# The router's input of a mixer: fifteen tiles turned by VectorE from rows read back in quarters, one tile still transposed by TensorE

## The chip, the cores and the metric

One core of one Trainium2 chip runs the whole program in one launch. The metric is the device time of that launch in microseconds (us), the median of several executions. The engines are named as in the profile: PE is TensorE (matmuls), PEld its weight loads, DVE is VectorE, ACT ScalarE, POOL GpSimd, SP the engine that here issues the plain DMAs.

## What is computed

One encoder layer over 2048 tokens of width 1024 in float32: a mixer (gated linear attention beside sliding-window attention) and then a mixture of experts, each added to the stream.

```python
h = x + token_mixer(rms_norm(x, norm1_w), ...)            # (2048, 1024)
u2 = rms_norm(h, norm2_w)                                 # h * rstd(h) * norm2_w
gp = softmax(u2 @ w_group + b_group)                      # 4 groups, the best one is taken
el = (u2 @ w_router + b_router).reshape(T, 4, 8)          # 8 experts in each group, top 2 taken
y  = h + sum over the 2 experts of gate * ((silu(u2 @ w_gate[e]) * (u2 @ w_up[e])) @ w_down[e])
out = rms_norm(y, final_norm_w)
```

The change touches only how the product of `u2` with the 4 + 32 = 36 router columns gets its left side with the 1024 features on partitions. The factor rstd(h) is one number per token and is put on the 36 results afterwards (L731), so the matmul needs only h transposed, times `norm2_w`.

## The kernel before

**Tiles and stages.** The 2048 tokens are 16 tiles of 128 (`NT = 16`). The first half of the program, the mixer, is a software pipeline of 18 iterations, i = 0 to 17 (`NT + 1`). Iterations 0, 1, 16 and 17 are written out, 2 to 15 are a loop over pairs. Every engine runs its own step function (`pe_iter`, `act_iter`, `dve_iter`, `pool_iter`, `sp_iter`) in a fixed order, and they meet at semaphores. Behind the mixer come the routing (places of the tokens in the experts' lists) and a loop over 32 experts.

**What iteration i does.** It projects tile i, finishes attention and output projection of tile i-1 and adds it to x, and routes tile i-2. On PE the order is: `qk` (32 matmuls of the input projection, L303), **eight transposes of h of tile i-2 (`u2Ta`, `u2Tb`, L292)**, `att` (L351), `dS` (L362), `v` (8 matmuls of 512 columns, L297), **router (8 matmuls, L377)**, the transposes of the softmax (`pTp`, `pTc`, L292 from g_t and sc), the sum of the router's two halves (L389), `g`, `og`, `ob`, `kv`, `mixAT`, `qb`, `wo` (L325), `s` (L471) and `keT`. The trace shows an fp32 matmul as two records and a transpose as one.

**The order of DVE** in iteration i around the change: softmax normalisation of tile i-1 (L676), a copy (L683), bias of `qk` (L685), **the two copies of the transposed h out of PSUM into `u2T`, times `norm2` (L691)**, `normalise_h` (L655, h times rstd, in place), the masked copies of `att` (L703), the two state updates (L710, L717), bias of `v` (L724), and much later the sums `h = x + wo` of tile i-1 (L794, counted by `h_ready`).

**The queue of SP** (`sp_iter`) in iteration i, in this order, each behind its wait: load x of tile i+1 (L243) and its transposed copy (L246), store the normalised h of tile i-2 as `v2` (L249), load x of tile i into the h buffer (L254), and, once `h_ready` says that tile i-1 is summed, store h of tile i-1 to DRAM (L257). SP waits in order, so what stands behind a wait is late when the wait is.

**PSUM.** The jobs of `JOBS` take the eight banks in turn (job k uses bank k modulo 8); `bank_free` waits for the reader of the job that had the bank before. `runs` says which job runs in which iteration.

**The first loads** (`loads`): weights and constants in one fixed order on SP; the output projection, the router weights `w_r` and their biases come last, counted by `w_out_loaded` (7 DMAs, `W_OUT`), which PE waits for at the first `wo` in iteration 1.

Of the kernel before, what the change touches and what calls it, by code (L numbers as in the profile page):

```python
# [20 lines left out]
ALU = mybir.AluOpType  # L21
# [3 lines left out]
P = 128  # L25
SEQ, D = 2048, 1024
NT = SEQ // P
KD = D // P
CHUNK = 64
EPS = 1e-6  # L30
HA, DK, DV, LOWRANK = 4, 64, 128, 16
HB, HD = 8, 64
WK = P + CHUNK
QKA, VA = HA * DK, HA * DV
# [8 lines left out]
NG, EPG = 4, 8  # L43
# [17 lines left out]
def wait(eng, sem, n):  # L61

    if not (isinstance(n, int) and n <= 0):
        eng.wait_ge(sem, n)
# [53 lines left out]
def mixer(nc, sem, bank, A, C, scratch, ctx):  # L118


    def sb(name, shape, dt=F32):
        return ctx.enter_context(nc.sbuf_tensor(name, shape, dt))

    w_in = sb("w_in_sb", [P, KD, IN_W])
    w_out = sb("w_out_sb", [P, KD, D])
    b_tm = sb("b_tm", [P, C_LR + 2 * HD + LOWRANK])
    b_fm = sb("b_fm", [P, 9])
    norm1 = sb("norm1_sb", [P, KD])
    gnorm = sb("gnorm_sb", [P, DV])
    w_a2 = sb("w_a2_sb", [LOWRANK + 1, QKA])  # L130
    sinks = sb("sinks_sb", [P, HB])
    w_r = sb("w_r_sb", [P, KD, NR])
    b_r = sb("b_r_sb", [P, NR])
    alibi = sb("alibi", [P, HB, WK])
    within = sb("within", [P, QKA])
# [37 lines left out]
    pTp = sb("pTp", [P, 4, P])  # L173
    pTc = sb("pTc", [P, HB, P])
    halves = sb("halves", [P, P])
    ident, norm2, logits = C["ident"], C["norm2"], C["logits"]
    m_, nm, sums, esink, den, rden = (sm[:, n, :] for n in range(6))

    b_tm_vb = b_tm[:, C_LR:C_LR + 2 * HD + LOWRANK]

    def loads(sp):

        sp.dma_start(x[:, :], A["x"][0:P, :]).then_inc(sem("x_loaded"), 16)
        sp.dma_start(xT[:, :, :], A["x_t"][0]).then_inc(sem("xT_loaded"), 16)
        for lo, hi in ((0, C_V), (C_V, C_G), (C_G, C_LR), (C_LR, IN_W)):
            for dst, src, end in ((S_KB, C_KB, IN_W), (S_LR, C_LR, C_QB), (S_QB, C_QB, C_KB)) if lo == C_LR else ((lo, lo, hi),):
                sp.dma_start(w_in[:, :, dst:dst + end - src], A["w_in"][0, :, src:end].rearrange("(k p) n -> p k n", p=P))\
                    .then_inc(sem("w_qb_loaded" if src == C_QB else f"w_in_loaded{lo}"), 16)
            if lo == C_QK:
                sp.dma_start(b_fm[:, :], A["b_fm"]).then_inc(sem("b_qk_loaded"), 16)  # L190
            if lo == C_V:
                sp.wait_ge(sem("ss1_ready"), 1)
                sp.dma_start(x[:, :], A["x"][P:2 * P, :]).then_inc(sem("x_loaded"), 16)
                sp.wait_ge(sem("uT_ready"), 2)
                sp.dma_start(xT[:, :, :], A["x_t"][1]).then_inc(sem("xT_loaded"), 16)
            if lo == C_G:
                for dst, src in [(b_tm[:, C_V:C_LR], A["b_in"][0:1, C_V:C_LR].to_broadcast([P, C_LR - C_V])),
                                 (b_tm_vb[:, 0:2 * HD], A["b_in"][0:1, C_VB:IN_W].to_broadcast([P, 2 * HD])),
                                 (b_tm_vb[:, 2 * HD:], A["b_in"][0:1, C_LR:C_QB].to_broadcast([P, LOWRANK])),
                                 (within[:, :], A["c_within"]), (w_a2[:, :], A["w_a2"])]:  # L200
                    sp.dma_start(dst, src).then_inc(sem("consts"), 16)
        for dst, src in [(sinks[:, :], A["swa_sinks"].to_broadcast([P, HB])),
                         (gnorm[:, :], A["gla_norm_w"].to_broadcast([P, DV])),
                         (causal[:, :], A["c_causal"]),
                         (alibi[:, :, :], A["c_alibi"])]:
            sp.dma_start(dst, src).then_inc(sem("late_consts"), 16)
        sp.dma_start(w_out[:, 0:HA, :], A["w_out"][0, 0:VA, :].rearrange("(k p) n -> p k n", p=P)).then_inc(sem("w_out_loaded"), 16)
        for gg in range(2):
            rows = A["w_out"][0, VA + gg * 4 * HD:VA + (gg + 1) * 4 * HD, :]
            sp.dma_start(w_out[gg * HD:(gg + 1) * HD, HA:KD, :], rows.rearrange("(c p) n -> p c n", p=HD)).then_inc(sem("w_out_loaded"), 16)  # L210
        sp.dma_start(w_r[:, :, 0:NG], A["w_group"][0].rearrange("(k p) n -> p k n", p=P)).then_inc(sem("w_out_loaded"), 16)
        sp.dma_start(w_r[:, :, NG:NR], A["w_router"][0].rearrange("(k p) n -> p k n", p=P)).then_inc(sem("w_out_loaded"), 16)
        sp.dma_start(b_r[:, 0:NG], A["b_group"].to_broadcast([P, NG])).then_inc(sem("w_out_loaded"), 16)
        sp.dma_start(b_r[:, NG:NR], A["b_router"].to_broadcast([P, NE])).then_inc(sem("w_out_loaded"), 16)

# [12 lines left out]
        for b in range(SPARE // P):  # L228
            sp.dma_start(spare[b], src).then_inc(sem("spare_cleared"), 16)

    FIRST, CONSTS, LATE, W_OUT = 6 * 16, 5 * 16, 4 * 16, 7 * 16

    rider = (sem("first_consts"), FIRST)

    def tile_rows(ap, t):
        return ap[t * P:(t + 1) * P, :] if isinstance(t, int) else ap[bass.ds(t * P, P), :]

    def sp_iter(sp, i, par):

        if not isinstance(i, int) or 1 <= i < NT - 1:  # L240
            wait_apart(sp, rider, (sem("ss1_ready"), i + 1))
            nxt = i + 1 if isinstance(i, int) else (i + 1) & (NT - 1)
            sp.dma_start(x[:, :], tile_rows(A["x"], nxt)).then_inc(sem("x_loaded"), 16)  # L243
            wait_apart(sp, rider, (sem("uT_ready"), 2 * i + 2))
            src = A["x_t"][nxt] if isinstance(nxt, int) else A["x_t"][bass.ds(nxt, 1)].rearrange("o p k q -> p (o k) q")
            sp.dma_start(xT[:, :, :], src).then_inc(sem("xT_loaded"), 16)  # L246
        if not isinstance(i, int) or i >= 2:
            wait_apart(sp, rider, (sem("v2_ready"), i - 1))
            sp.dma_start(tile_rows(scratch["v2"], i - 2), h[:, par, :]).then_inc(sem("v2_stored"), 16)  # L249
        if not isinstance(i, int) or i < NT:  # L250
            if isinstance(i, int) and i == 1:
                clear_spare(sp)
            wait_apart(sp, rider, (sem("v2_stored"), 16 * (i - 1)))
            sp.dma_start(h[:, par, :], tile_rows(A["x"], i)).then_inc(sem("xr_loaded"), 16)  # L254
        if not isinstance(i, int) or 1 <= i <= NT:
            wait_apart(sp, rider, (sem("h_ready"), 2 * i))
            sp.dma_start(tile_rows(scratch["h"], i - 1), h[:, 1 - par, :]).then_inc(sem("h_stored"), 16)  # L257


    def runs(k, i):  # L260

        lag = JOBS[k][1]
        return not isinstance(i, int) or 0 <= i - lag < NT + (lag < 0)

    def bank_free(k, i):
# [13 lines left out]
    def pe_iter(pe, i, par):  # L279
# [91 lines left out]
        if on("router"):  # L371
            if isinstance(i, int):
                wait(pe, sem("w_out_loaded"), W_OUT)
            wait(pe, sem("u2T_ready"), 2 * (i - 2) + 2)
            for k in range(KD):
                a = 64 * (k % 2)
                m = pe.matmul(bk["router"][a:a + NR, 0:P], w_r[:, k, :], u2T[:, k, :], start=k < 2, stop=k >= KD - 2,  # L377
                              skip_group_check=True)
            m.then_inc(sem("router_done"), 1)

        if on("pTp"):
# [247 lines left out]
    def dve_iter(v_, i, par):  # L629
# [48 lines left out]
        if new:  # L678
            if isinstance(i, int) and i == 0:
                wait(v_, sem("b_qk_loaded"), 16)  # L680
            if not isinstance(i, int) or i >= 1:
# [2 lines left out]
            wait(v_, sem("qk_done"), i + 1)  # L684
            dve.tensor_tensor(qk[:, :].rearrange("p (a b) -> p a b", a=4), BK["qk"][:, :].rearrange("p (a b) -> p a b", a=4),  # L685
                              b_fm[:, 5:9].unsqueeze(2).to_broadcast([P, 4, P]), ALU.add).then_inc(sem("qk_ready"), 1)
        if old2:
            for n, name in enumerate(("u2Ta", "u2Tb")):
                wait(v_, sem(name + "_done"), i - 1)
                wait(v_, sem("router_done"), i - 2)  # L690
                dve.tensor_tensor(u2T[:, 4 * n:4 * n + 4, :], BK[name][:, :].rearrange("p (a b) -> p a b", a=4),  # L691
                                  norm2[:, 4 * n:4 * n + 4].unsqueeze(2).to_broadcast([P, 4, P]), ALU.mult)\
                    .then_inc(sem("u2T_ready"), 1)
            if not isinstance(i, int) or i <= NT:
                normalise_h(i - 2)
        if old:
            for a in range(2):
                if isinstance(i, int) and i == 1:
# [7 lines left out]
        if old:  # L706
# [9 lines left out]
            for pr in range(2):  # L716
                m = dve.scalar_tensor_tensor(S[:, par, pr, :], Smid[:, pr, :], dec[:, 2 * pr + 1:2 * pr + 2],  # L717
                                             BK["dS1"][:, pr * DV:(pr + 1) * DV], ALU.mult, ALU.add)
            m.then_inc(sem("S_ready"), 1)
        if new:  # L720
            wait(v_, sem("v_done"), i + 1)
            if isinstance(i, int) and i == 0:
                wait(v_, sem("consts"), CONSTS)
            dve.tensor_tensor(v[:, par, :], BK["v"][:, :], b_tm[:, C_V:C_G], ALU.add).then_inc(sem("v_ready"), 1)  # L724
            if not isinstance(i, int) or i + 1 < NT:
                normalise_x(i + 1)
        if old2:
# [10 lines left out]
        if new:  # L738
            wait(v_, sem("g_done"), i + 1)
            wait(v_, sem("gm_ready"), i)  # L740
            dve.tensor_tensor(g[:, :], BK["g"][:, :], b_tm[:, C_G:C_LR], ALU.add).then_inc(sem("g_ready"), 1)
        if old:

            wait(v_, sem("rstdg_ready"), i)
# [986 lines left out]
```

## Time and profile before

| what | value |
|---|---|
| three runs | 1797.32, 1798.38 and 1799.09 us; median 1798.38 us |
| the profiled execution | 1797.4 us, of which the trace's span holds 1795.1 us |
| mean granted TensorE clock | 0.989 of full speed |
| PE busy (matmul records) | 1733.0 us, 97% of the span |
| DVE, ACT, POOL busy | 37%, 29%, 22% |

The profile lists each instruction with its start and length, and what the engine's idle time before it ended on. Matmul records overlap, since matmuls are pipelined: the time that a group of them takes on PE is the distance from its first start to the first start of the next group, not the sum of the lengths. The mixer takes about the first 960 us; one loop iteration is 56.9 us (the same add, L794, starts at 396.38 and at 453.25 us).

### The profile page before, as it was taken

The page shows a single profiled execution, that of the slowest core. Times are in us where ns is not written, and L with a number is a line of the kernel's source. Part 1 is how long each engine was busy: PE and PEld are TensorE (multiplying, and loading weights), DVE is VectorE, ACT ScalarE, POOL GpSimd, SP SyncE. Part 2 cuts the span into 40 slices and gives each one's busy share as a digit, 9 for nine tenths or more (in the row PEclk, how much of TensorE's full clock was granted, in tenths as well). Part 3 has the DMA queues.
Part 4 walks back from the last instruction along what each step waited for, and adds up shares of the span by engine and source line. Part 5 has one row for each costly group of instructions (what it writes and reads, how often), then busy time and mean ns, then how long its engine had stood idle before and what let it go on. Part 6 is the DMA issues. An engine that isn't in the chain of part 4 may idle for free. (4 is left out here: it accounts for less than half of the span.)

```text
span 1795.1 us, 31916 instructions
## 1 busy us (share of the span) xinstructions
PE 1733.0 (97%) x11402; PEld 1292.1 (72%) x11403; DVE 662.1 (37%) x1720; ACT 512.2 (29%) x1333; POOL 387.5 (22%) x522
## 2 busy tenths in 40 slices
PE   6899999999999999999978999999999999999996
PEld 5677676766667676676746778788778888878784
DVE  1344345533454344544457222222223222222222
ACT  1444424444344333443333111111111111111111
POOL 0001010000100011010100334343434343434333
PEclk9999999999999999999989999999999999999998
DMA  9411011111110011100123889889999899999994
GB/s 355 111 59 37 25 59 58 43 35 39 58 58 35 23 58 58 58 35 23 58 78 133 270 275 354 309 299 332 331 329 346 302 327 326 345 305 352 327 316 139
DMA packets 135208, 317.79 MB, mean 177 GB/s; under 512 B 19413, under 2 KB 23738, under 8 KB 135172
## 3 DMA queue, kind: packets, MB, share of 16 engines
q1 hardware_dynamic: 109540, 261.93, 42.3%
q0 software_dynamic: 24768, 55.26, 8.7%
q8 instruction: 25, 0.41, 0.1%
q10 hardware_dynamic: 864, 0.10, 0.0%
q14 instruction: 11, 0.09, 0.0%
HBM read 286.79 MB, written 59.77 MB: 193 GB/s over the span
## 5 line engine op out<-in xcount | busy, mean ns | idle before, releaser
L303 PE MATMUL bank<-uT,w_in_sb 128*128 128x128 f32 x2304 | 277.2, 279 | 2.3 <-DVE uT L647 2.3
L303 PEld LDWEIGHTS bank<-uT,w_in_sb 128*128 128x128 f32 x2304 | 268.1, 195 | 11.1 <-issue 8.9
L1279 PEld LDWEIGHTS bank<-xT,wts 128*128 128x128 f32 x2048 | 252.1, 193 | 27.4 <-issue 24.8
L1279 PE MATMUL bank<-xT,wts 128*128 128x128 f32 (+2 forms) x2048 | 257.0, 285 | 7.8 <-issue 4.2
L297 PE MATMUL bank<-w_in_sb,uT 128*128 128x512 f32 (+1 forms) x768 | 261.5, 494 | 0.0
L1292 PE MATMUL bank<-xT,wts 128*128 128x128 f32 (+2 forms) x2048 | 247.9, 282 | 0.0
L1292 PEld LDWEIGHTS bank<-xT,wts 128*128 128x128 f32 x2048 | 245.0, 191 | 0.0
L1320 PE MATMUL bank<-wts,hT 128*128 128x512 f32 x512 | 233.3, 598 | 0.1
L325 PE MATMUL bank<-w_out_sb,mixT 128*128 128x512 f32 x512 | 222.7, 593 | 1.5 <-ACT mixT L521 0.8
L297 PEld LDWEIGHTS bank<-w_in_sb,uT 128*128 128x128 f32 x768 | 127.1, 190 | 110.2 <-issue 110.2
L827 POOL TENSOR_SCALAR ss<-ss 128x1 f32<-128x1 f32 (+1 forms) x49 | 9.4, 191 | 821.2 <-ACT junk L571 439.5
L325 PEld LDWEIGHTS bank<-w_out_sb,mixT 128*128 128x128 f32 x512 | 96.0, 190 | 116.5 <-issue 114.3
L1320 PEld LDWEIGHTS bank<-wts,hT 128*128 128x128 f32 x512 | 92.2, 190 | 98.4 <-issue 98.3
L1388 DVE TENSOR_TENSOR hT<-bank,sg 128x160 f32<-128x160 f32 x128 | 41.6, 325 | 252.3 <-PE bank L1292 244.2
L1344 ACT ACTIVATE squares<-sums_quarters 128x256 bf16<-128x256 f32 x32 | 13.3, 417 | 372.6 <-DVE sums_quarters L1396 372.6
L1412 DVE SCALAR_TENSOR_TENSOR rows<-sums,means,fw 128x1024 f32<-128x1024 f32 x32 | 41.1, 1285 | 147.4 <-issue 121.1
L1159 POOL DMA_INDIRECT sums<-h_dram,movec x32 | 35.8, 1118 | 195.8 <-DMA h_dram<-sums_quarters,movec 195.0
L1347 ACT ACTIVATE squares<-sums 128x1024 bf16<-128x1024 f32 x32 | 33.8, 1057 | 151.5 <-DVE sums L1404 151.5
L1404 DVE SCALAR_TENSOR_TENSOR sums<-bank,gatec,sums 128x512 f32<-128x512 f32 x64 | 47.8, 748 | 67.8 <-PE bank L1320 67.8
L1334 ACT ACTIVATE sg<-bank 128x160 f32<-128x160 f32 x128 | 38.8, 303 | 116.9 <-PE bank L1279 113.6
L581 ACT ACTIVATE sc<-sc,sm 128x192 f32<-128x192 f32 x128 | 56.3, 441 | 50.5 <-DVE sm L816 50.5
L1246 PEld LDWEIGHTS bank<-ident,xg 128*128 128x128 f32 x330 | 39.4, 141 | 17.5 <-issue 17.5
(255 smaller groups left out, 1880.0 us busy)
## 6 DMA issues: line engine op xcount, KB each, us to landing
wts<-w_gate_in SPq DMA_DIRECT2D x32, 2048.0 KB
wts<-w_up_in SPq DMA_DIRECT2D x32, 2048.0 KB
wts<-w_down_in SPq DMA_DIRECT2D x32, 2048.0 KB, 10.9
x_sb<-x_in SPq DMA_DIRECT2D x17, 512.0 KB, 3.6
xT_in<-x_t_in SPq DMA_DIRECT2D x17, 512.0 KB, 4.3
w_in_sb<-w_in_in SPq DMA_DIRECT2D x4, 2048.0 KB, 12.0
h_sb<-x_in SPq DMA_DIRECT2D x16, 512.0 KB, 3.3
h_dram<-h_sb SPq DMA_DIRECT2D x16, 512.0 KB, 2.9
```

The lines of the kernel that those rows point to most:

```text
L297: m = pe.matmul(bk[name][:, col:col + hi - lo], uT[:, k, :], w_in[:, k, lo:hi], start=k == 0, stop=k == KD - 1)
L303: m = pe.matmul(bk[name][0:hi - lo, col:col + P], w_in[:, k, lo:hi], uT[:, k, :], start=k == 0, stop=k == KD - 1)
L325: m = pe.matmul(bk[f"wo{n}"][:, :], mixT[:, k, :], w_out[:, k, n * 512:(n + 1) * 512], start=k == HA, stop=k == HA - 1)
L581: act.activation(sc[:, hh, :], sc[:, hh, :], ACT.Exp, bias=nm[:, hh:hh + 1], accum_out=sums[:, hh:hh + 1])
L1246: m = pe.transpose(XB[j % 2][:, c * P:(c + 1) * P], src, ident)
L1279: m = pe.matmul(G[m_ % 2][:, 0:w], wg[:, k, m_ * P:(m_ + 1) * P], xT[:, k, 0:w], start=k == 0, stop=k == KD - 1)
L1292: m = pe.matmul(U[m_ % 2][:, 0:w], wu[:, k, m_ * P:(m_ + 1) * P], xT[:, k, 0:w], start=k == 0, stop=k == KD - 1)
L1320: m = pe.matmul(YB[half][:, :], hT[:, k, 0:P], wd[:, k, half * 512:(half + 1) * 512], start=k == 0, stop=k == KF - 1)
L1334: act.activation(sg[:, m_, 0:n_], G[m_ % 2][:, 0:n_], ACT.Silu).then_inc(sem(pre + "sg_ready"), 1)
L1388: nc.vector.tensor_tensor(hT[:, m_, 0:n_], U[m_ % 2][:, 0:n_], sg[:, m_, 0:n_], ALU.mult)\
L1404: nc.vector.scalar_tensor_tensor(base[:, cols], YB[half][:, :], gatec[:, 0:1], base[:, cols], ALU.mult, ALU.add)\
L1412: nc.vector.scalar_tensor_tensor(rows[:, :], base[:, :], mean[:, 2:3], K["fw"][:, :], ALU.mult, ALU.mult).then_inc(sem("scaled"), 1)
```

## The change

For the tiles 0 to 14 the transposes on PE are gone. After the store of h of a tile, SP waits until it has landed, and loads it back with four DMAs: quarter a (256 of the 1024 features) of all 128 tokens goes to the 32 partitions of group a, as four blocks of 32 tokens, so that partition 32a + j holds the rows j, 32 + j, 64 + j and 96 + j. One VectorE block transpose in place (each 32x32 block by itself) then puts 32 features on the partitions of each group and the tokens along the free dimension. The router's weights are loaded a second time with their rows in this order (`w_rq`, arranged on the host), and `norm2` is multiplied into them once, in iteration 1. The eight router matmuls read their moving side as four runs of 32 columns. The last tile (iteration 17) goes through PE as before. Other lines only shrink the bias buffer `b_tm` to what is used of it.

```diff
@@ def mixer @@
+    w_rq = sb("w_r_quarters", [P, KD, NR])
+    norm2c = sb("norm2_quarters", [P, KD])
...
+    u2Q = u2T[:, :, :].rearrange("p k q -> p (k q)").rearrange("p (t k j) -> p t k j", t=4, k=KD)
@@ loads @@
         sp.dma_start(w_r[:, :, NG:NR], A["w_router"][0].rearrange("(k p) n -> p k n", p=P)).then_inc(sem("w_out_loaded"), 16)
+        sp.dma_start(w_rq[:, :, 0:NG], A["w_group_q"][0].rearrange("(k p) n -> p k n", p=P)).then_inc(sem("w_out_loaded"), 16)
+        sp.dma_start(w_rq[:, :, NG:NR], A["w_router_q"][0].rearrange("(k p) n -> p k n", p=P)).then_inc(sem("w_out_loaded"), 16)
+        sp.dma_start(norm2c[:, :], A["norm2_q"]).then_inc(sem("w_out_loaded"), 16)
@@
-    FIRST, CONSTS, LATE, W_OUT = 6 * 16, 5 * 16, 4 * 16, 7 * 16
+    FIRST, CONSTS, LATE, W_OUT = 6 * 16, 5 * 16, 4 * 16, 10 * 16
@@ sp_iter, behind the store of h @@
+        if not isinstance(i, int) or 1 <= i < NT:
+            wait_apart(sp, rider, (sem("h_stored"), 16 * i), (sem("router_done"), i - 1))
+            quarters = tile_rows(scratch["h"], i - 1).rearrange("(t j) (a c) -> a j t c", t=4, a=4)
+            for a in range(4):
+                sp.dma_start(u2T[a * TAIL:(a + 1) * TAIL, :, :].rearrange("j k q -> j (k q)").rearrange("j (t c) -> j t c", t=4), quarters[a])\
+                    .then_inc(sem("h_quarters_loaded"), 16)
@@ runs @@
-        lag = JOBS[k][1]
+        name, lag = JOBS[k][:2]
+        if name in ("u2Ta", "u2Tb"):
+            return isinstance(i, int) and i == NT + 1
@@ pe_iter, router @@
+                wait(pe, sem("w_rq_ready"), 1)
...
-                m = pe.matmul(bk["router"][a:a + NR, 0:P], w_r[:, k, :], u2T[:, k, :], start=k < 2, stop=k >= KD - 2,
-                              skip_group_check=True)
+                if isinstance(i, int) and i == NT + 1:
+                    w_k, u_k = w_r[:, k, :], u2T[:, k, :]
+                else:
+                    w_k, u_k = w_rq[:, k, :], u2Q[:, :, k, :]
+                m = pe.matmul(bk["router"][a:a + NR, 0:P], w_k, u_k, start=k < 2, stop=k >= KD - 2, skip_group_check=True)
@@ dve_iter @@
-        if old2:
+        if isinstance(i, int) and i == NT + 1:
             for n, name in enumerate(("u2Ta", "u2Tb")):
-                wait(v_, sem(name + "_done"), i - 1)
+                wait(v_, sem(name + "_done"), 1)
...
-            if not isinstance(i, int) or i <= NT:
-                normalise_h(i - 2)
+        elif old2:
+            wait(v_, sem("h_quarters_loaded"), 64 * (i - 1))
+            turned = u2T[:, :, :].rearrange("p k q -> p (k q)")
+            dve.transpose(turned, turned).then_inc(sem("u2T_ready"), 2)
+            normalise_h(i - 2)
@@ dve_iter, behind the state updates @@
+        if isinstance(i, int) and i == 1:
+            wait(v_, sem("w_out_loaded"), W_OUT)
+            dve.tensor_tensor(w_rq[:, :, :], w_rq[:, :, :], norm2c[:, :].unsqueeze(2).to_broadcast([P, KD, NR]), ALU.mult)\
+                .then_inc(sem("w_rq_ready"), 1)
```

## Rows read from the trace of the kernel before

**Rows 1.** The page: span and busy time of each engine.

```profile
span 1795.1 us, 31916 instructions
...
PE 1733.0 (97%) x11402; PEld 1292.1 (72%) x11403; DVE 662.1 (37%) x1720; ACT 512.2 (29%) x1333; POOL 387.5 (22%) x522
```

**Rows 2.** Busy time by stretch: one of the thirteen alike from 110 us on.

```profile
core 0: us, PE busy (x) PEld busy (x) DVE busy (x) ACT busy (x) POOL busy (x), PEclk, DMA share, GB/s
...
395.00:452.00 57.00, 57.00 (x364) 38.78 (x363) 26.02 (x74) 22.46 (x60) 5.19 (x8) 1.00 0.13 46
```

**Rows 3.** Timeline of PE in a loop iteration: start, length, group, records.

```profile
400.51 7.31 PE L303 MATMUL bank<-uT,w_in_sb 128*128 128x128 f32 x64
407.66 1.04 PE L292 MATMUL bank<-ident,h_sb 128*128 128x128 f32 x8
408.62 0.46 PE L351 MATMUL bank<-qdkiT 64*64 64x64 f32 x16
...
416.52 1.07 PE L377 MATMUL bank<-u2T,w_r_sb 128*36 128x128 f32 x16
```

**Rows 4.** Timeline of PE in iteration 1, which has no h transposes.

```profile
60.21 9.26 PE L303 MATMUL bank<-uT,w_in_sb 128*128 128x128 f32 x64
69.39 0.46 PE L351 MATMUL bank<-qdkiT 64*64 64x64 f32 x16
```

**Rows 5.** Timeline of DVE and ACT in the iteration of rows 3.

```profile
412.05 1.28 DVE L691 TENSOR_TENSOR u2T<-bank,norm_sb 128x512 f32<-128x512 f32 x2
...
419.67 1.07 ACT L490 ACTIVATE junk<-x_sb 128x1024 bf16<-128x1024 f32 x1
```

**Rows 6.** Groups by line and shape: count, busy us, mean ns.

```profile
L676 DVE TENSOR_TENSOR sc<-sc,sm 128x1024 f32<-128x1024 f32 x14 | 17.1, 1219 | 0.0
...
L292 PE MATMUL bank<-ident,h_sb 128*128 128x128 f32 x104 | 13.5, 273 | 0.0
```

**Rows 7.** Timeline of SP's issues in the same iteration.

```profile
400.53 0.36 SPq L257 DMA_DIRECT2D h_dram<-h_sb  x1
401.30 0.33 SPq L243 DMA_DIRECT2D x_sb<-x_in  x1
402.09 0.33 SPq L246 DMA_DIRECT2D xT_in<-x_t_in  x1
```

**Rows 8.** DMA issues: KB each, median us from issue to landing.

```profile
xT_in<-x_t_in SPq DMA_DIRECT2D x17, 512.0 KB, 4.3
...
h_sb<-x_in SPq DMA_DIRECT2D x16, 512.0 KB, 3.3
h_dram<-h_sb SPq DMA_DIRECT2D x16, 512.0 KB, 2.9
```

**Rows 9.** Stretches of the first loads, columns as in rows 2.

```profile
36.00:40.00 4.00, 4.00 (x23) 2.80 (x22) 0.69 (x1) 0.00 (x0) 0.00 (x0) 1.00 1.02 414
...
44.00:48.00 4.00, 4.00 (x36) 3.80 (x34) 0.00 (x0) 0.21 (x1) 0.00 (x0) 1.00 1.02 199
```

**Rows 10.** Timeline of SP's issues at the end of the first loads.

```profile
35.71 12.55 SPq L212 DMA_DIRECT2D w_r_sb<-w_router_in x1
48.31 7.06 SPq L213 DMA_DIRECT2D b_r_sb<-b_group_in x1
```

**Rows 11.** Timeline of iteration 1: DVE, ACT and PE behind those loads.

```profile
77.40 0.69 DVE L724 TENSOR_TENSOR v_sb<-bank,b_tm 128x512 f32<-128x512 f32 x1 [3.14 <-PE bank L297]
...
79.28 1.07 ACT L490 ACTIVATE junk<-x_sb 128x1024 bf16<-128x1024 f32 x1
...
86.96 1.08 PE L420 MATMUL bank<-pTc,vb_sb 128*64 128x256 f32 x8
```

**Rows 12.** Timeline of iteration 16: SP, DVE and PE.

```profile
912.21 0.35 SPq L257 DMA_DIRECT2D h_dram<-h_sb  x1
...
923.07 1.28 DVE L691 TENSOR_TENSOR u2T<-bank,norm_sb 128x512 f32<-128x512 f32 x2
...
924.50 1.93 PE L377 MATMUL bank<-u2T,w_r_sb 128*36 128x128 f32 x16 [8.76 <-DVE u2T L691]
```

More of the change, by code:

```diff
@@ L125, in mixer @@
     w_out = sb("w_out_sb", [P, KD, D])
-    b_tm = sb("b_tm", [P, C_LR + 2 * HD + LOWRANK])
+    b_tm = sb("b_tm", [P, C_LR - C_V + 2 * HD + LOWRANK])
     b_fm = sb("b_fm", [P, 9])
@@ L175, in mixer @@
     halves = sb("halves", [P, P])
+    u2Q = u2T[:, :, :].rearrange("p k q -> p (k q)").rearrange("p (t k j) -> p t k j", t=4, k=KD)
     ident, norm2, logits = C["ident"], C["norm2"], C["logits"]
     m_, nm, sums, esink, den, rden = (sm[:, n, :] for n in range(6))
-    b_tm_vb = b_tm[:, C_LR:C_LR + 2 * HD + LOWRANK]
+    b_tm_vb = b_tm[:, C_LR - C_V:]
     def loads(sp):
@@ L196, in loads @@
             if lo == C_G:
-                for dst, src in [(b_tm[:, C_V:C_LR], A["b_in"][0:1, C_V:C_LR].to_broadcast([P, C_LR - C_V])),
+                for dst, src in [(b_tm[:, 0:C_LR - C_V], A["b_in"][0:1, C_V:C_LR].to_broadcast([P, C_LR - C_V])),
                                  (b_tm_vb[:, 0:2 * HD], A["b_in"][0:1, C_VB:IN_W].to_broadcast([P, 2 * HD])),
@@ L723, in dve_iter @@
                 wait(v_, sem("consts"), CONSTS)
-            dve.tensor_tensor(v[:, par, :], BK["v"][:, :], b_tm[:, C_V:C_G], ALU.add).then_inc(sem("v_ready"), 1)
+            dve.tensor_tensor(v[:, par, :], BK["v"][:, :], b_tm[:, 0:VA], ALU.add).then_inc(sem("v_ready"), 1)
             if not isinstance(i, int) or i + 1 < NT:
@@ L740, in dve_iter @@
             wait(v_, sem("gm_ready"), i)
-            dve.tensor_tensor(g[:, :], BK["g"][:, :], b_tm[:, C_G:C_LR], ALU.add).then_inc(sem("g_ready"), 1)
+            dve.tensor_tensor(g[:, :], BK["g"][:, :], b_tm[:, VA:2 * VA], ALU.add).then_inc(sem("g_ready"), 1)
         if old:
@@ L1719 @@
     a["norm1_t"] = np.ascontiguousarray(a.pop("norm1_w").reshape(KD, P).T)
+    a["norm2_q"] = np.ascontiguousarray(a["norm2_w"].reshape(4, KD, TAIL).transpose(0, 2, 1).reshape(P, KD))
+    for name in ("w_group", "w_router"):
+        rows = a[name].reshape(4, KD, TAIL, -1).transpose(1, 0, 2, 3)
+        a[name + "_q"] = np.ascontiguousarray(rows).reshape(1, D, -1)
     a["norm2_t"] = np.ascontiguousarray(a.pop("norm2_w").reshape(KD, P).T)
```

## The prediction

> **What bounds the kernel now.** I read the page first: PE is busy in 97% of the span, no other engine in more than 37% [rows 1]. That is an average, so next the busy time by stretch: in the thirteen loop stretches PE is busy for the whole stretch at the full granted clock (2.4 GHz), DVE for 26 of 57 us, ACT for 22, and the DMA engines for an eighth [rows 2]. The list of waits has no wait of PE on another engine between 130 and 905 us. So in the loop a microsecond less on PE is a microsecond less of time, as long as nobody else becomes late. Then the timelines around the change, for two things: what the eight transposes take on PE, and how early each of the others is.
>
> **What goes from PE.** The transposes of a tile start at 407.66 and the next group, `att`, at 408.62: 0.96 us for eight [rows 3]. Some of that is the handover to `att`, which stays. Iteration 1 has no h transposes, and there `att` starts 0.08 us before the records of `qk` end (60.21 + 9.26 = 69.47 against 69.39) [rows 4]. Put behind the `qk` of rows 3 (end 407.82), `att` would start at 407.74 instead of 408.62. That is 0.88 us a tile, my value; its bounds are 0.8 and 0.96. It counts where PE is the bound, in iterations 2 to 15, so 14 times: 14 x 0.88 = 12.3 us (11.2 to 13.4). The rows' mean length of 273 ns a transpose [rows 6] is latency and overlaps; eight of it would be 2.18 us, over twice the distance between the groups.
>
> By the Trainium skill ("TensorE: Matmul & The Clock Gate", Part 4: PE-mode transpose) a 128x128 transpose takes about 275 ns in one kernel's context, mostly access latency. This trace agrees with the length (273 ns), but not with it as a price. By it the sum would be 14 x 2.2 = 31 us.
>
> In iteration 16 PE gains nothing: it stands idle for 8.76 us ahead of the router, which waits for DVE's u2T [rows 12]. There the DVE's own step counts, and iteration 17 does what it did.
>
> **The matmuls of the router** stay eight, with the same 36 stationary columns and 128 moving ones; only the moving side is four runs of 32 columns. All sixteen records now take 1.07 us [rows 3]. No row shows runs of 32. Below: the same; above: twice, if each run had to be filled anew. L420 streams two blocks of 128 with a gap and takes 1.08 us for 16 records of 256 columns [rows 11], in line with ungapped ones. I take 0.
>
> **DVE's work.** Out go the two PSUM copies, 1.28 us together; in comes one block transpose of 128x1024 [rows 5]. The trace has no such instruction. Nearest is another pass over 128x1024 with the same reading and writing, L676, 1.22 us [rows 6]. Bounds: 0.6 us (half of L676, if two columns went at a time) and 4.9 us (four times L676, if 4-byte elements went through in pieces). I take 1.22, so DVE is where it was. What covers a longer one: u2T is started at 412.05, the router begins at 416.52 - 0.88 = 415.64, and the handover takes about 0.15 us (end of L691 at 924.35, router at 924.50 [rows 12]). Up to 3.4 us are free; at 4.3 us the gain is eaten.
>
> **The new round trip through DRAM** is the part that can hurt. Store of h issued at 400.53 [rows 7], landed 2.9 us later [rows 8], at 403.4. Only now SP issues four loads. Two issues with a wait between them are 0.79 us apart, of which 0.33 is the issue [rows 7]: four take 1.3 to 3.2 us, the last goes out at 404.8 to 406.6. A 512 KB load lands 3.3 us after issue [rows 8], so all four are there at 408.1 to 409.9. DVE asks at 412.05. The loads write 32 partitions each. The second part of `w_out` goes to 64 partitions only and moves 199 GB/s with the DMA engines fully busy, against 414 GB/s for full ones [rows 9]. If 32 halved it once more, 4 x 128 KB at 100 GB/s are 5.2 us, and behind the start at 403.4 with 2.9 us of fixed time the end is 411.5. Still ahead of 412.05. PE stalls only when they land after 415.64 - 0.15 - 1.22 = 414.3.
>
> The Trainium skill ("SBUF — State Buffer", Door 1: The DMA port swizzle) says that 32 partitions reach as many ports as 64 do, so the same rate. The half rate for 64 agrees with the rows above; for 32 no run here shows it. By it the transfers take 2.6 us instead of 5.2.
>
> **What queues behind SP's new wait.** SP now stands still for 2.9 us plus the four issues, so the load of x for the tile after next goes from 401.30 to at most 406.6 + 0.8 = 407.4 and lands by 411; ACT squares it at 419.67 [rows 5]. The transposed x is used later still, and the store of v2 waits for DVE's `normalise_h` behind u2T anyway. In iteration 15 the loads of the routing constants and of the first expert weights move back by up to 6 us; they are used only behind the last iterations and the routing. So: 0. The DMA engines, an eighth busy [rows 2], get a sixth transfer of 512 KB on five an iteration.
>
> **Iteration 16.** Store issued at 912.21, quarters there by 912.21 + 2.9 + 3.2 + 3.3 = 921.6 (923.3 by the slow rate); DVE asks at 923.07 [rows 12]. Change 1.22 - 1.28 = -0.06 us; bounds -0.7 and +3.6. I take 0.
>
> **The first loads.** Two tables of 1024 short pieces and one small one stand ahead of the biases on SP. Before, the larger one and the bias behind it held SP for 12.55 and 7.06 us [rows 10], mostly, I think, because the queue was full of `w_out`. The new ones cost between 1 us (three bare issues) and 19.6 us (all of it once more). Up to about 18 us nothing is late: DVE's wait for them, with a multiply over 128x288 of about 0.45 us, sits in a hole of 3.14 us ahead of 77.40, and the bank of `v` is wanted only at 86.96 [rows 11]. At 19.6 us x of tile 2, the second load behind the biases (which end at 55.4), would be issued at 76.1 and land, behind 512 KB more, at 80.9 against ACT's 79.28 [rows 11]: up to 1.6 us. I take 0.
>
> **Sum.** -12.3 us. The profiled execution took 1797.4 us (span 1795.1), which becomes 1785.1; the median of the runs is 1.0 us above it: 1786.1 us. With the bounds that cost nothing else: 1785.0 to 1787.2, and 1788.8 with the first loads' 1.6. What this measurement can't tell from no change is 0.2%, 3.6 us.
>
> **The rivals.**
> *The loads run one after another* (slower). Four times 3.3 us behind 403.4 end at 416.6; with 1.22 and 0.15 the router starts at 418.0, 2.33 us late, 1.45 more than is saved: 14 x 1.45 = 20, and in iteration 16 the quarters come at 928.3, 5.2 us after DVE asks. 1798.4 + 25.5 = 1824 us. It turns into a loss from landings after 415.2. Against it: the load of the transposed x is issued 0.8 us behind that of x [rows 7] and lands 4.3 us later [rows 8]; one after another it would be 3.3 - 0.8 + 4.3 or so, near 7. Chance 0.05.
> *The loads land between 414.3 and 415.2*, for instance by slow 32-partition writes of 1 KB pieces: gain partly gone, 1788 to 1798. Chance 0.05.
> *DVE's transpose is slow*: at 4.9 us the router is 0.58 us later than before, 14 x 0.58 + 3.6 = +12, 1810 us; at 4.3 no change in the loop. Chance 0.04.
> *The router's matmuls take double*: +1.07 - 0.88 = +0.19 a tile, 2.7 us, and up to 1.9 in iteration 16, where they take 1.93 us [rows 12]: 1801 to 1803 us, about no change. Chance 0.04.
> *The transposes cost their length*: 14 x (2.18 - 0.08) = 29 us, 1769 us. Against it the distance of 0.96 us between two starts. Chance 0.02.
> *The start is late* by up to 1.6 us, the rest as forecast: 1786 to 1788.8. Chance 0.10.
>
> **Numbers.** The forecast itself has 0.70 and with the late start 0.80. The range 1783.5 to 1791 holds both and a part of the second rival. Faster by over 0.2%: 0.80 + 0.02 + 0.04 of the late landings = 0.86. Same: 0.01 of the late landings, 0.02 of the router, 0.01 of DVE = 0.04. Slower: 0.05 + 0.02 + 0.03 = 0.10.
>
> **What would show it.** L292 from h_sb has 8 records in all instead of 128; between `qk` and `att` nothing lies on PE, and an iteration is 56.0 us instead of 56.9 (distance of the adds L794). PE is busy throughout the loop stretches. The DVE transpose takes about 1.2 us and starts right behind the bias of `qk`, not behind a DMA. Wrong would be: PE idle ahead of L377 on DVE, DVE idle ahead of the transpose on a load of u2T, router records further apart than 0.067 us, or a hole at 77 us on a load.

## The result, and the profile after

The changed kernel takes 1786.4 us (median of four runs, 1782.57 to 1789.11) against 1798.55 us before (median of four, 1797.32 to 1799.09): ratio 0.9936, 95% interval 0.9922 to 0.9949. The forecast was 1786.1. The profiled execution is the slowest of the four, 1789.1 us with a span of 1786.8.

One loop iteration of the changed kernel on PE's timeline, the counterpart of [rows 3]:

```profile
396.08 7.31 PE L317 MATMUL bank<-uT,w_in_sb 128*128 128x128 f32 x64
403.32 0.46 PE L365 MATMUL bank<-qdkiT 64*64 64x64 f32 x16
...
411.22 1.07 PE L396 MATMUL bank<-u2T,w_r_quarters 128*36 128x128 f32 x16
```

The transposes between `qk` and `att` are gone, and `att` starts 0.07 us before the records of `qk` end, as it did in iteration 1 before [rows 4]. The router's 16 records with runs of 32 columns take the same 1.07 us. The stretch of one iteration by busy time (columns as in [rows 2]) still shows PE busy throughout, now for 56.0 us, and the DMA share up from 0.13 to 0.17:

```profile
392.00:448.00 56.00, 56.00 (x356) 37.95 (x355) 25.74 (x73) 22.48 (x60) 5.21 (x8) 1.00 0.17 56
```

SP and DVE in the same iteration, from the timeline, for [rows 5] and [rows 7]:

```profile
396.14 0.35 SPq L263 DMA_DIRECT2D h_dram<-h_sb  x1
398.90 1.86 SPq L268 DMA_DIRECT2D u2T<-h_dram  x4
401.14 0.35 SPq L249 DMA_DIRECT2D x_sb<-x_in  x1
...
407.03 0.68 DVE L703 TENSOR_TENSOR qk_sb<-bank,b_fm 128x512 f32<-128x512 f32 x1
407.63 1.24 DVE L715 STREAM_TRANSPOSE u2T<-u2T 128x1024 f32<-128x1024 f32 x1
```

SP issues the four loads 2.76 us behind the store's issue and is through in 1.86 us. They take 2.6 to 4.0 us from issue to landing (median 2.8, all 60 of them), in this iteration at most 3.2 us. The last goes out at about 400.4, so all are there before 404, 3.6 us or more ahead of DVE's transpose at 407.63. DVE's transpose follows the bias of `qk` with no idle time. In the list of waits of the stretch from 130 to 890 us PE waits for nobody.

### The profile page after: what moved, and what is told of

It is laid out like the page before. It is cut to its first block and busy times, and to the rows that moved or that the text cites. A ratio compares the mean times of both kernels' runs of the same rounds, so it can differ in the third digit from the quotient of the medians.

```text
span 1786.8 us, 31816 instructions
## 1 busy us (share of the span) xinstructions
PE 1718.3 (96%) x11282; PEld 1277.9 (72%) x11283; DVE 659.6 (37%) x1706; ACT 512.5 (29%) x1333; POOL 388.6 (22%) x522
## 5 line engine op out<-in xcount | busy, mean ns | idle before, releaser
L1304 PEld LDWEIGHTS bank<-xT,wts 128*128 128x128 f32 x2048 | 250.2, 192 | 31.2 <-issue 27.0
L1304 PE MATMUL bank<-xT,wts 128*128 128x128 f32 (+2 forms) x2048 | 255.5, 284 | 10.9 <-issue 8.2
L1345 PEld LDWEIGHTS bank<-wts,hT 128*128 128x128 f32 x512 | 92.2, 190 | 99.8 <-issue 99.6
## 6 DMA issues: line engine op xcount, KB each, us to landing
wts<-w_down_in SPq DMA_DIRECT2D x32, 2048.0 KB, 10.9
w_in_sb<-w_in_in SPq DMA_DIRECT2D x4, 2048.0 KB, 11.7
```

Source lines behind the costliest of these rows:

```text
L1304: m = pe.matmul(G[m_ % 2][:, 0:w], wg[:, k, m_ * P:(m_ + 1) * P], xT[:, k, 0:w], start=k == 0, stop=k == KD - 1)
L1345: m = pe.matmul(YB[half][:, :], hT[:, k, 0:P], wd[:, k, half * 512:(half + 1) * 512], start=k == 0, stop=k == KF - 1)
```

## Where the 12 us came from, and where half a microsecond went back

The sum of h (second of the two adds of an iteration) is at 395.19 and 451.15 us now, 55.96 us apart; before, the second adds were at 399.62 and 456.46, 56.84 apart. That is 0.88 us an iteration, and it is 0.86 to 0.89 in each of the fourteen. When the transposes of `keT` end the loop, the changed kernel is at 899.74 us where the old one was at 912.04: 12.30 us. At the first matmul of the experts it is at 978.46 against 990.18: 11.7 us. The missing 0.6 is lost in iteration 16 (0.9 there, of which 0.3 is regained in the routing). PE's timeline there, for [rows 12]:

```profile
902.52 0.46 PE L365 MATMUL bank<-qdkiT 64*64 64x64 f32 x16 [2.33 <-DVE sc L829]
...
912.16 1.93 PE L396 MATMUL bank<-u2T,w_r_quarters 128*36 128x128 f32 x16 [8.69 <-DVE u2T L715]
914.02 1.12 PE L306 MATMUL bank<-ident,g_t 128*128 128x128 f32 x4
914.93 1.92 PE L306 MATMUL bank<-ident,sc 128*128 128x128 f32 x8
...
921.36 7.10 PE L339 MATMUL bank<-w_out_sb,mixT 128*128 128x512 f32 x16 [0.84 <-ACT mixT L539]
```

The router waits for DVE as long as before (8.69 against 8.76 us) and runs at the lower clock level, as before. But the softmax transposes (L306 from sc) take 1.92 us where they took 1.33, and from router to `wo` it is 9.20 us instead of 8.25. The granted clock (third number from the right) shows it:

```profile
912.00:914.00 2.00, 1.84 (x16) 1.51 (x16) 1.91 (x7) 0.00 (x0) 0.00 (x0) 0.50 1.01 367
914.00:916.00 2.00, 2.00 (x12) 1.98 (x11) 1.06 (x4) 1.14 (x3) 0.00 (x0) 0.50 0.99 393
916.00:918.00 2.00, 2.00 (x13) 2.00 (x13) 0.26 (x1) 1.20 (x2) 0.00 (x0) 0.63 0.13 47
```

It returns from 1.2 to 2.4 GHz at about 917.5, 5.3 us behind the router's start; before, it returned 3.4 us behind it (granted 0.50 at 924 to 926, 0.54 to 928, 1.00 from 928).

Single executions also differ in two other parts. One is the start: the second add of iteration 1 comes between 112.97 and 115.48 us over the twelve profiles of this study (114.51 before, 114.44 changed). The other is the expert part, whose code the change does not touch. From the first expert matmul to the end the profiled executions took 804.9 us (before) and 808.3 (changed); over the twelve profiles it ranged from 802.2 to 808.9, and two profiles of the same changed kernel took 808.3 and 804.0. PE idles there by varying amounts (10.9 us ahead of L1304, 7.8 ahead of its counterpart before). The profile names no engine or transfer that ended most of this idle time; that it is a wait for the experts' weights is a guess.

## Experiments

**1. The transposes put back, everything else changed.** Eight transposes of a constant tile, read by nobody, at the old place and into the old banks.

```diff
+            if not isinstance(i, int) or 2 <= i <= NT:
+                for s, cnt in bank_free(INDEX[name], i):
+                    wait(pe, s, cnt)
+                for c in range(4):
+                    pe.transpose(bk[name][:, c * P:(c + 1) * P], w_out[:, 0, c * P:(c + 1) * P], ident)
```

> The changed kernel, with eight transposes of a constant tile put back on PE in iterations 2 to 16, at the old place and into the old banks; nobody reads them. Theory (the whole gain is PE's time for the transposes; the round trip through DRAM, SP's wait and DVE's block transpose cost nothing): an iteration is 56.84 us again and the time is that of the kernel before, 1798.5 us, within 2 us. Rival (part of the gain comes from elsewhere, such as PE's waits for h or DVE's saved work, or the new transfers cost something): the time lies away from 1798.5 by that part; above it if the transfers cost.

Measured: 1796.4 us against 1796.3 us before on the same chip, ratio 1.0001 (0.9992 to 1.0009, 12 and 17 runs). The adds are at 398.33 and 455.17, 56.84 us apart. The round trip, SP's wait, three more first loads and DVE's transpose together cost nothing that this can see (the interval is about 1.5 us wide to each side), and the whole gain is PE's time for transposes. In iteration 16 the softmax transposes are fast again:

```profile
911.90 1.12 PE L358 MATMUL bank<-ident,w_out_sb 128*128 128x128 f32 x8 [0.72 <-DVE sc L834]
...
923.16 1.93 PE L401 MATMUL bank<-u2T,w_r_quarters 128*36 128x128 f32 x16 [8.68 <-DVE u2T L720]
...
925.92 1.07 PE L306 MATMUL bank<-ident,sc 128*128 128x128 f32 x8
```

The idle time itself is as long (8.68 us), and the clock is back 2.8 us behind the router's start. It is tempting to say that the transposes ahead of the idle time bring the clock back sooner. Experiment 2 speaks against it.

**2. Twice as many.** The same with `for c in (*range(4), *range(4))`, 16 transposes.

> The changed kernel with 16 instead of 8 unread transposes of a constant tile on PE in iterations 2 to 16. Theory (a transpose costs PE the distance between two starts, 0.11 to 0.12 us): an iteration is 57.7 to 57.8 us, 0.85 to 0.96 us above the run with eight; in all 12 to 13.5 us more, 1808 to 1810. Rival (it costs its length of 273 ns): 2.2 us an iteration more, 1827 us.

Measured: 1805.5 us. The iteration is 57.70 us (adds at 402.44 and 460.14): 0.86 more for eight more, 0.107 us each. From start to start it is 1.84 us for the 16:

```profile
410.49 1.91 PE L358 MATMUL bank<-ident,w_out_sb 128*128 128x128 f32 x16
412.33 0.46 PE L370 MATMUL bank<-qdkiT 64*64 64x64 f32 x16
```

The length of a record (273 ns) is no price. The single time is 9 us above the median of experiment 1, where 14 x 0.86 = 12 were due, and below the expected 1808 to 1810. At the first expert matmul the profiled executions of the two are 12.15 us apart (1001.00 against 988.85), as expected; the rest is scatter (the expert part took 802.2 us here, the shortest of all twelve).

In iteration 16 the clock returns later than with eight transposes, and the softmax transposes are slower again:

```profile
935.15 1.93 PE L401 MATMUL bank<-u2T,w_r_quarters 128*36 128x128 f32 x16 [8.45 <-DVE u2T L720]
...
937.92 1.72 PE L306 MATMUL bank<-ident,sc 128*128 128x128 f32 x8
```

All profiles in which PE was left idle ahead of this router (us; the return of the clock is read from stretches of 0.25 us):

| kernel | transposes ahead | idle time | clock back behind the router's start | router to `wo` |
|---|---|---|---|---|
| before | 8 | 8.76 | 3.4 | 8.25 |
| experiment 1 | 8 | 8.68 | 2.8 | 7.99 |
| experiment 2 | 16 | 8.45 | 4.2 | 8.65 |
| changed, in three profiles (experiments 7 and 8 run it alike up to here) | 0 | 8.67 to 8.69 | 5.3 to 5.5 | 9.17 to 9.27 |
| experiments 3, 4, 5, 6 | 0 | 11.30, 16.23, 10.78, 13.89 | 4.4, 3.7, 4.4, 6.0 | 8.74, 8.42, 8.77, 9.53 |

The later the clock is back, the longer the way from router to `wo`: that is shown. Why it comes back later in the changed kernel is not. Twice the transposes did not bring it back sooner than eight did, and with none at all the return varies from 3.7 to 6.0 us.

**3. The loads one after another.** SP waits for each quarter before it issues the next.

```diff
-            for a in range(4):
+            for step, a in enumerate((0, 1, 2, 3)):
+                if step:
+                    wait_apart(sp, rider, (sem("h_quarters_loaded"), 16 * 4 * (i - 1) + 16 * step))
```

> The changed kernel, but SP waits for each quarter's load before it issues the next, so they run one after another. Theory (the round trip is free as long as it ends about 1.4 us ahead of the router, at 409.8 on the time line of the changed kernel, 13.7 us behind the issue of the store): the four take 4 x 2.9 us behind the store's landing and end at 410.3, right at the edge: 0 to 0.7 us a tile, 0 to 10 us, and up to 3.3 us more in iteration 16; 1786 to 1800. The rival from the prediction, with 3.3 us a load, would say 1.5 us a tile more than is saved, 1824.

Measured: 1792.4 us, a single time, within the expected range. Now DVE waits for the load in every iteration (1.6 us in the one below), yet PE hardly waits: twice in the loop, 1.5 us in all, and most iterations are 56.0 us.

```profile
DVE u2T L717 <- DMA u2T<-h_dram: 28.4, 14, 3.3
PE bank L398 <- DVE u2T L717: 1.5, 2, 1.1
```

```profile
457.65 8.36 SPq L270 DMA_DIRECT2D u2T<-h_dram  x4
...
468.22 1.25 DVE L717 STREAM_TRANSPOSE u2T<-u2T 128x1024 f32<-128x1024 f32 x1 [1.64 <-DMA u2T<-h_dram]
...
470.15 1.07 PE L398 MATMUL bank<-u2T,w_r_quarters 128*36 128x128 f32 x16
```

In the first lines of the pair the columns are us in total, times, longest. The transpose ends at 469.47 and the router wants to start at 470.15: the edge of the slack. At the first expert matmul this kernel is 5.3 us behind the changed one (983.75 against 978.46). Of that 2.0 us are lost in the loop, in a few iterations (57.15 us the longest), 2.1 in iteration 16, where the router starts 2.6 us later in the iteration, and 1.0 at the start, where profiles differ by 2.5 anyway. The prediction's slower rival supposed this chain with 3.3 us a load and 1.45 us lost in each iteration; at the measured 2.5 us from issue to landing even the chain loses hardly anything in the loop.

**4. Six loads in a chain,** order (0, 1, 0, 1, 2, 3), two quarters loaded twice.

> As the run with four loads in a chain, but two of the quarters are loaded twice, six loads in a chain. Theory: the last lands at 396.14 + 2.6 + 6 x 2.9 = 416.1, 6.3 us behind the point at which PE starts to wait: 14 x 6.3 = 88 us, and 9 us in iteration 16: about 1883 us. PE's wait ahead of the router on DVE's u2T and DVE's wait on the load appear. Rival (the slack is larger, the router could slip behind other work): much less than 88 us.

Measured: 1892.1 us, 9 us above the expectation. PE waits for DVE in all 14 iterations, 70.0 us in sum, and the loop is 99.6 us longer than in the changed kernel. The iterations alternate: where PE waits 4.6 to 4.7 us (4.4 in the first) they are 62.3 us, which is the wait and 1.7 us more; where it waits 5.1 to 5.7 us they are 63.8 to 64.1 us, the wait and 2.4 to 2.8 more. So past the edge the round trip sets the time, and it costs more than the wait that the trace shows. The clock falls in every one of them: within 0.2 us of the router's start where the wait is the shorter one, 1.2 to 2.0 us ahead of it, still in the wait, where it is the longer one.

**5. and 6. DVE's transpose three and five times** in place, an odd number, so the tile comes out the same. The edit is that of three; five has `range(4)` and 10 in place of 6. PE waits for the last of them.

```diff
+            for turn in range(2):
+                dve.transpose(turned, turned).then_inc(sem("u2T_ready"), 2)
+                v_.wait_ge(sem("u2T_ready"), 6 * (i - 2) + 2 * (turn + 1))
```

> The changed kernel with the block transpose done three times in place (the result is that of one). Theory (DVE's transpose is free up to 3.4 us a tile): three take 3.7 to 3.8 us, so PE waits 0.2 to 0.5 us a tile ahead of the router, 3 to 7 us, and 2.5 us in iteration 16: 1792 to 1796. Rival (DVE's later work binds first, or nothing does): a wait at another place, or none.

Measured: 1789.0 us, a single time, 3 us below the expected 1792 to 1796. The mixer did what was expected: PE waits about 0.3 us for DVE in 13 of the 14 iterations, 3.7 in all, and the iteration is 56.32 us, 0.36 more, as the 0.07 us by which the router used to overlap the work before it are gone too. The first expert matmul is at 984.19, 5.7 us behind the changed kernel, and the expert part then took 802.5 us against 808.3.

```profile
407.77 2.58 DVE L716 STREAM_TRANSPOSE u2T<-u2T 128x1024 f32<-128x1024 f32 x2
410.46 1.25 DVE L718 STREAM_TRANSPOSE u2T<-u2T 128x1024 f32<-128x1024 f32 x1
...
411.76 1.07 PE L396 MATMUL bank<-u2T,w_r_quarters 128*36 128x128 f32 x16 [0.30 <-DVE u2T L718]
```

Three take 3.94 us from the start at 407.77 to the end at 411.71, and the router starts 0.37 us later than it would have. So 3.5 to 3.6 us were free, where the prediction had 3.4 with a handover of 0.15 us; in the loop the handover is 0.05.

> The changed kernel with the block transpose done five times in place (the result is that of one). The run with three showed the wait of PE only in small amounts. Theory (free until DVE's transposes end 0.15 us ahead of the router): five take 6.3 us against 3.44 us free, 2.9 us a tile, 14 x 2.9 = 40 us, and 5 us in iteration 16: 1831 us. Rival (the turn's delay is passed on to later work of DVE and PE waits there as well): more than 3.2 us a tile.

Measured: 1849.2 us, 18 us above the expectation. PE waits 2.9 to 3.0 us in an iteration (2.25 in the first), as expected. In 8 of the 14 iterations, though, the iteration is 60.7 us (adds at 413.42 and 474.08, for one), 4.7 more than in the changed kernel. In five others it is 59.05, 3.1 more, which is the wait and hardly anything else, and the first, with its shorter wait, is 2.3 us longer than it was. Where 1.7 us are missing they lie in PE's work behind the wait:

```profile
432.54 1.41 PE L396 MATMUL bank<-u2T,w_r_quarters 128*36 128x128 f32 x16 [3.00 <-DVE u2T L718]
...
434.78 1.90 PE L306 MATMUL bank<-ident,sc 128*128 128x128 f32 x8
...
553.94 1.07 PE L396 MATMUL bank<-u2T,w_r_quarters 128*36 128x128 f32 x16 [3.01 <-DVE u2T L718]
...
555.43 1.04 PE L306 MATMUL bank<-ident,sc 128*128 128x128 f32 x8
```

```profile
429.00:432.00 3.00, 0.53 (x2) 0.00 (x0) 2.79 (x3) 0.00 (x0) 0.00 (x0) 1.00 0.00 0
432.00:434.00 2.00, 1.47 (x17) 1.07 (x18) 1.94 (x6) 0.02 (x1) 0.00 (x0) 0.78 0.00 0
434.00:436.00 2.00, 2.00 (x10) 2.00 (x11) 1.93 (x6) 1.25 (x4) 0.00 (x0) 0.50 0.65 262
436.00:438.00 2.00, 2.00 (x9) 1.31 (x8) 0.15 (x1) 1.76 (x3) 0.00 (x0) 0.87 0.44 100
```

The granted clock falls to 1.2 GHz behind the idle time, about 0.6 us after the router has started at 432.54, and is back at 2.4 GHz by 437. It falls in exactly the 8 iterations that are 60.7 us long; in the one at 553.94 the wait is the same 3.01 us and the clock stays at 2.4 GHz. What decides between the two is left open. The eight times 1.7 us, 13 us, are most of what the expectation lacked. A wait of 0.3 us (experiment 5) never had such a tail. The rival of this run (later work binds too) is out: PE waits nowhere else.

**7. The last tile too by way of DRAM.** Loads, transpose and `w_rq` for all 16 tiles, no h transposes on PE.

```diff
-        if not isinstance(i, int) or 1 <= i < NT:
+        if not isinstance(i, int) or 1 <= i <= NT:
...
-            return isinstance(i, int) and i == NT + 1
+            return False
```

> The changed kernel, with the last tile too by way of DRAM, quarters and block transpose, and no h transposes on PE at all. Theory (in iteration 17 nothing lies between the last sum and the router that could hide the round trip): store 2.6, four issues 1.9, landing 2.9 and transpose 1.2 us come ahead of the router, 8.7 us from the last add to the router instead of 2.5 to 3: 6 us more, and 1 to 2 us for a lower clock behind the idle time: 1792 to 1795, ratio 0.997 to 0.9985. Rival (the routing behind it has slack for it): as the changed kernel.

Measured: 1794.9 us, ratio to before 0.9989 (0.998 to 0.9998): 8.5 us above the changed kernel on the same chip. PE's idle time ahead of the last router is 10.2 us, DVE's ahead of its transpose 8.1, and both the router and the routing matmuls that keep PE busy behind it run at the lower clock (12 records in 5.37 us, against 2.84):

```profile
945.92 1.25 DVE L715 STREAM_TRANSPOSE u2T<-u2T 128x1024 f32<-128x1024 f32 x1 [8.09 <-DMA u2T<-h_dram]
947.31 1.93 PE L396 MATMUL bank<-u2T,w_r_quarters 128*36 128x128 f32 x16 [10.21 <-DVE u2T L715]
...
950.34 5.37 PE L1009 MATMUL bank<-rank_c 128*128 128x256 f32 x12
```

The same round trip that costs nothing where DVE asks 11.5 us behind the store's issue costs its whole length, 8.0 us from the store's issue at 937.91 to DVE's transpose, where nothing covers it.

**8. and 9. The changed kernel again, and PE kept busy in iteration 16.** Sixteen matmuls of 128x256 on constant data ahead of the router, into a bank that has no job there.

```diff
+        if isinstance(i, int) and i == NT:
+            for s, cnt in bank_free(INDEX["v"], i):
+                wait(pe, s, cnt)
+            for c in range(16):
+                pe.matmul(bk["v"][:, 0:2 * P], w_out[:, 0, 0:P], w_out[:, 1, 0:2 * P], start=True, stop=True)
```

> The changed kernel, with 16 matmuls of 128x256 on constant data put into the idle time of PE ahead of the router in iteration 16. Theory: in the changed kernel the router starts there behind 8.69 us of idle time at the lower clock level (16 records in 1.9 us instead of 1.07), and the records stay slow until about 917; with PE busy until just ahead of the router the router and the transposes behind it take half, so 2 to 3 us less in all, 1783.5 to 1784.5 against 1786.4. Rival: the time behind the router is set by ACT and DVE (softmax copies), not by PE's clock: within 1 us of the changed kernel.

Measured: 1783.3 us, ratio 0.9925 (0.9911 to 0.9939). Then the changed kernel and this one were measured once more, both on one chip:

> The changed kernel once more, unaltered, on one chip with the next two. Theory: 0.88 us a tile in 14 iterations, 12.3 us less than the kernel before, less 0.6 us that iteration 16 gives back: ratio 0.9934. The rest of the difference between single executions is in the expert part, so it averages out. Rival (part of the gain of the first measurement was chance there): ratio 0.996 or above, or 0.991 or below.

> The changed kernel with the 16 matmuls that keep PE busy ahead of the router of iteration 16, once more, now on the same chip as the changed kernel. Theory (router at the high clock level; the trace of the first run has the distance from keT to the first routing matmuls at 39.3 us against 41.3): 2.0 us below the changed kernel, ratio to before 0.9923. Rival (the 2 us are lost again later): equal to the changed kernel.

Measured: the changed kernel 1786.4 us against 1796.3, ratio 0.9948 (0.9935 to 0.9962), a gain of 9.9 us. That is less than in the first measurement, with overlapping intervals, and the expected 0.9934 lies just outside. With the added matmuls it is 1782.6 us, ratio 0.9926 (0.9912 to 0.994). The first profile with them shows the router at the high level:

```profile
904.40 8.86 PE L386 MATMUL bank<-w_out_sb 128*128 128x256 f32 x32
913.19 1.07 PE L402 MATMUL bank<-u2T,w_r_quarters 128*36 128x128 f32 x16
...
920.36 7.11 PE L340 MATMUL bank<-w_out_sb,mixT 128*128 128x512 f32 x16 [0.84 <-ACT mixT L545]
```

The clock fell at 905.0 all the same, but was back at 908.5, ahead of the router. From router to `wo` it is 7.17 us instead of 9.20, 2.0 less (7.21 in the second profile). From the transposes of `keT` at the loop's end to the first expert matmul it is 77.2 and 77.9 us, against 78.7 and 78.9 in the two profiles of the changed kernel, so 0.8 to 1.7 us of it are left. The medians on the one chip differ by 3.8 us, more than that accounts for; of the 2.6 us between the two profiled executions there, 1.2 were there already before iteration 16. The kernel with the added matmuls has the lowest medians of this study.

## Why the prediction held, step by step

- *PE is the bound in the loop, a microsecond there is one of time*: shown by experiments 1 and 2, with 8 and 16 transposes put back.
- *0.88 us a tile, 14 times, 12.3 us*: 0.88 an iteration and 12.30 at the end of the loop. The distance between group starts, corrected by the handover seen in iteration 1, was the right price; the record lengths would have said more than twice as much.
- *The router's matmuls take the same*: 1.07 us for 16 records with runs of 32. One reading behind this was wrong: L420's 1.08 us are 8 records of 256 columns [rows 11], not 16. Eight of 256 are as many columns as sixteen of 128, so it did speak for "no cost by the gap".
- *DVE's transpose 1.22 us*: 1.233 to 1.239 us over 15, against bounds of 0.6 and 4.9. *Free up to 3.4 us*: three in place brought 0.3 us of wait, so 3.5 to 3.6 were free.
- *The round trip lands between 408 and 410*, on the old time line, 7.6 to 9.4 us behind the store's issue: it took about 7.5 to 8. The four issues took 1.86 us, in the forecast interval of 1.3 to 3.2. The 100 GB/s that the forecast allowed for 32 partitions did not show: between 400.5 and 402.5, when the quarters and the beginning of the next load of x were under way, 234 GB/s moved.
- *The first loads cost nothing*: SP was through with the biases at 59.2 instead of 55.8 us, 3.3 us later, in a possible 1 to 20. DVE's multiply (0.45 us) stood at 74.18, in the hole that was named for it. The second bias ended at 55.84 before (55.41 is its issue), not 55.4 as the prediction has it; nothing hangs on it.
- *Iteration 16 gives and takes nothing*: here the sum was off by 1 us. DVE's step was right (1.24 against 1.28 us), but the clock comes back later behind the router, which the prediction did not look at: 0.95 us from router to `wo`, of which 0.6 is left at the experts. Why it comes back later is open.
- The rivals: loads one after another did not happen, and when forced (experiment 3) cost 2 us in the whole loop. The mechanism and its price held. That the median came out within 0.3 us of the forecast is luck: iteration 16 takes back 0.6, the two kernels' starts and expert parts vary by microseconds, and the second measurement of the same two kernels gave 9.9 us instead of 12.15.

Left open: what makes the expert part vary by some 6 us between executions, whether the added inputs in DRAM have a share in it, and what decides when the clock falls and returns. None of it was tried.

## What to carry to other kernels

Price a group of pipelined matmuls by the distance to the next group's start, at a place with and one without it, not by record lengths. A detour through DRAM of about 8 us and a VectorE transpose are free where the consumer stands 15 us down a queue of saturated TensorE work, and cost their full length at the end of the pipeline: use them in the loop and keep the direct way for the last tile. Once TensorE does wait for 3 us or more, the clock can fall behind the wait and add 1.7 to 2.8 us to it; look at the granted clock in every iteration, as a single one can be the exception. Work without a reader just ahead of the consumer can buy part of that back (2.0 us from router to `wo` in iteration 16, of which 0.8 to 1.7 were left at the experts).

## What the runs showed of the hardware

- A VectorE transpose of 128x1024 float32, in place, 32x32 blocks: 1.235 us, about the time of a two-operand pass over as many elements (1.22).
- Four loads of 128 KB to 32 partitions each, issued within 1.9 us: 2.6 to 4.0 us from issue to landing; one at a time 2.5 us.
- A PE wait of 0.3 us in each iteration cost 0.36 us. One of 3.0 us cost 3.1 us in five iterations and 4.7 us in the eight in which the clock fell. Waits of 4.6 to 4.7 us cost 6.3, waits of 5.1 to 5.7 us cost 7.8 to 8.1, with the clock falling in all 14.
- In the 8 iterations with a 3.0 us wait in which it fell, the clock fell after work had begun again (433.1 against the router's start at 432.5 in one, 0.6 to 1.5 us behind it in all); in iteration 16, where PE idles for 8.7 us, it fell within the idle time (903.8, with the router at 912.16).
- Behind 8.5 to 8.8 us of idle time the clock came back 2.8 to 5.5 us after the router's start, and the stretch from router to `wo` took 7.99 to 9.27 us; at full clock it took 7.17 and 7.21.
